# The raw weights of the last stage in eleven buffers in place of five

### What does this kernel compute?

```python
def swiglu_ffn(x, w_gate, w_up, w_down):
    return (jax.nn.silu(x @ w_gate) * (x @ w_up)) @ w_down
...
    y_a = o.reshape(b, s, DN_V).astype(h.dtype) @ dn_w_o
...
    y_b = sg @ gm_w_o

    merged = jax.nn.sigmoid(gate_a) * y_a + jax.nn.sigmoid(gate_b) * y_b
    return merged @ w_out
...
        h = h + 0.5 * swiglu_ffn(rmsnorm(h, ffn1_norm_w[l]), ffn1_w_gate[l], ffn1_w_up[l], ffn1_w_down[l])
        h = h + hybrid_mixer(h, mix_norm_w[l], w_in[l], dn_conv_w[l], dn_a_log[l], dn_dt_bias[l],
                             dn_out_norm_w[l], dn_w_o[l], sgu_norm_w[l], sgu_norm_b[l], sgu_w_s[l],
                             sgu_b[l], gmlp_w_o[l], w_out[l])
        h = h + 0.5 * swiglu_ffn(rmsnorm(h, ffn2_norm_w[l]), ffn2_w_gate[l], ffn2_w_up[l], ffn2_w_down[l])
    return rmsnorm(h, final_norm_w)
```

### What does the change do?

The last stage's raw buffers are eleven: the five of before and six placed over tiles that are dead by then (four in or beside the region of `h`/`sgh` and `qf`, `sgl`, `go`, by their offsets). A list (`RAW_TAIL`) gives the order in which slots take them; it begins with three of the new ones. Each buffer's first load in the last stage waits for the last reader of the tile under it. Split buffers, the order of loads and the work of every engine stay as they were. Some semaphores that nothing used are no longer made (left out below).

```diff
--- before.py
+++ after.py
@@ -46,7 +46,7 @@
 KEPT = NB * KPS
 RMS_EPS, LN_EPS, L2_EPS = 1e-6, 1e-5, 1e-6
 RAW_RING, SPLIT_RING = 3, 3
-RAW_RING_E, SPLIT_RING_E = 5, 4
+RAW_TAIL, SPLIT_RING_E = (5, 6, 7, 3, 4, 0, 1, 2, 8, 9, 10), 4
 
 V_N1, V_NM, V_N2, V_DT, V_AL, V_SBIAS, V_CW = 0, 8, 16, 24, 25, 26, 34
 V_ALL = V_CW + 3 * HEADS * TAPS
@@ -203,20 +203,26 @@
             e_at[0] += 4 * KB
             assert e_at[0] <= DN_AT + DN_SIZE
             return tile(name, [P, DT * P], dt, e_at[0] - 4 * KB)
-        raws += [tail_tile(f"w_raw{s}", f32) for s in range(RAW_RING, RAW_RING_E)]
+        raws += [tail_tile(f"w_raw{s}", f32) for s in range(RAW_RING, RAW_RING + 2)]
+        raws += [tile(f"w_raw{RAW_RING + 2 + j}", [P, DT * P], f32, at) for j, at in enumerate(
+            (H_AT + 4 * KB, H_AT + 8 * KB, HH_AT, H_AT + 12 * KB, HH_AT + 4 * KB, HH_AT + 12 * KB))]
         his += [tail_tile(f"w_hi{s}", f32r) for s in range(SPLIT_RING, SPLIT_RING_E)]
         los += [tail_tile(f"w_lo{s}", f32r) for s in range(SPLIT_RING, SPLIT_RING_E)]
 
-        def ring(n, small, large):
-
-            def buffer(n):
-                return n % small if n < first_tail else (n - first_tail + small) % large
-            before = [m for m in range(max(0, n - 2 * large), n) if buffer(m) == buffer(n)]
+        def raw_buffer(n):
+            return n % RAW_RING if n < first_tail else RAW_TAIL[(n - first_tail) % len(RAW_TAIL)]
+
+        def split_buffer(n):
+            return n % SPLIT_RING if n < first_tail else (n - first_tail + SPLIT_RING) % SPLIT_RING_E
+
+        def ring(n, buffer):
+
+            before = [m for m in range(max(0, n - 2 * len(RAW_TAIL)), n) if buffer(m) == buffer(n)]
             return buffer(n), before[-1] if before else None
         raw_of, split_of, raw_fills, seen = [], [], [], {}
         for n in range(len(plan.kts)):
-            raw_of.append(ring(n, RAW_RING, RAW_RING_E))
-            split_of.append(ring(n, SPLIT_RING, SPLIT_RING_E))
+            raw_of.append(ring(n, raw_buffer))
+            split_of.append(ring(n, split_buffer))
             b = raw_of[n][0]
             seen[b] = seen.get(b, 0) + 1
             raw_fills.append(seen[b])
@@ -275,7 +281,7 @@
         def sem(name):
             return ctx.enter_context(nc.semaphore(name))
 
-        w_loaded = [sem(f"w_loaded{s}") for s in range(RAW_RING_E)]
+        w_loaded = [sem(f"w_loaded{s}") for s in range(len(RAW_TAIL))]
         w_hi_done, w_ready, w_ready_pool, w_used, acc_done = sem("w_hi_done"), sem("w_ready"), sem("w_ready_pool"), sem("w_used"), sem("acc_done")
         x_in = [[sem(f"x_in{p}_{k}") for k in range((DT, 2)[p])] for p in range(HALVES)]
         vec_in, cst_in, rows_in, fw_in = sem("vec_in"), sem("cst_in"), sem("rows_in"), sem("fw_in")
...
@@ -446,7 +452,16 @@
                 if before is not None:
                     sp.wait_ge(*lo_done(before))
                 if n >= first_tail and b >= RAW_RING and before is None:
-                    sp.wait_ge(ds["o"], 2)
+                    if b < RAW_RING + 2:
+                        sp.wait_ge(ds["o"], 2)
+                    elif b < RAW_RING + 4:
+                        sp.wait_ge(pr["mix_read"], NB)
+                    elif b == RAW_RING + 4:
+                        sp.wait_ge(ds["qS"], 2)
+                    elif b < RAW_RING + 7:
+                        sp.wait_ge(pr["yb"], NB)
+                    else:
+                        sp.wait_ge(tl["on"], 2)
                 sp.dma_start(raws[b][:, 0:slot_width(n)], slot_source(n)).then_inc(w_loaded[b], 16)
             sp.wait_ge(out_sem, 16 * NB)
 
```

More of the change, by code:

```diff
@@ L288, in build @@
         l2 = {n: sem(f"l2_{n}") for n in ("sq", "sum", "ln", "inv", "used")}
-        ab = {n: sem(f"ab_{n}") for n in ("z", "act", "dve", "t", "cols", "g", "gv", "gact")}
+        ab = {n: sem(f"ab_{n}") for n in ("z", "act", "dve", "cols", "gv", "gact")}
         ds = {n: sem(f"dn_{n}") for n in (
@@ L293, in build @@
             "S")}
-        pr = {n: sem(f"proj_{n}") for n in ("act", "hT", "bn", "var", "root", "inv", "z", "zw", "zs", "w_st", "gd", "mix",
-                                            "mix_read", "sg", "sgT", "sgh", "sgl", "yb")}
+        pr = {n: sem(f"proj_{n}") for n in ("act", "hT", "bn", "var", "root", "inv", "z", "zw", "zs", "w_st", "gd",
+                                            "mix_read", "sg", "sgh", "sgl", "yb")}
         tl = {n: sem(f"tail_{n}") for n in (
             "o_sq", "o_var", "o_root", "o_inv", "o_n", "on", "oT", "oh", "ol", "ya", "m", "mT", "mh", "ml", "h2", "n2_sq",
-            "n2_var", "n2_root", "n2_inv", "h2T", "x2h", "x2l", "silu", "hid", "hidT", "hh", "hl", "h3", "nf_sq", "nf_var",
+            "n2_var", "n2_root", "n2_inv", "h2T", "x2h", "x2l", "silu", "hid", "hidT", "hh", "hl", "h3", "nf_sq",
             "nf_sum", "nf_root", "nf_inv", "out")}
```

### Where does the old version spend its time?

The page is one execution under the profiler, slowest core; times in us unless marked ns, Lnnn a source line. Parts: engine busy times, 40 slices in busy tenths (PEclk is TensorE's granted clock), DMA queues, the critical chain, the costliest instruction groups (busy, mean ns, idle before and its releaser), DMA issues.

```text
span 1505.7 us, 25771 instructions; the slowest of 8 cores (1483.9 to 1505.7 us)
## 1 busy us (share of the span) xinstructions
PE 1392.0 (92%) x10938; PEld 1131.9 (75%) x10938; DVE 797.1 (53%) x1269; ACT 654.3 (43%) x982; POOL 240.2 (16%) x134
## 2 busy tenths in 40 slices
PE   4999999999999899999999999999779879978997
PEld 3888888888787777877887887777678657756765
DVE  4443444345676754444453455568635173437886
ACT  5232232233476424224423323456334756555775
POOL 1000000000572000000000000233224455640000
PEclk9999999999999999999999999999878768988998
DMA  4333333333422222222222221223123344547896
GB/s 138 114 97 96 98 98 98 98 91 84 155 84 70 84 85 59 83 75 81 71 85 72 71 75 55 76 76 93 57 86 88 112 139 134 162 145 248 286 325 211
DMA packets 47345, 167.76 MB, mean 111 GB/s; under 512 B 5280, under 2 KB 5424, under 8 KB 47232
## 3 DMA queue, kind: packets, MB, share of 16 engines
q1 hardware_dynamic: 45648, 161.04, 35.1%
q0 software_dynamic: 1296, 4.56, 1.0%
q10 hardware_dynamic: 288, 0.52, 0.1%
HBM read 165.58 MB, written 0.52 MB: 110 GB/s over the span
## 4 chain that ended last, share of the span: by engine, by line
PE 78%; DVE 8%; ACT 6%; DMA 5%; issue 2%; POOL 0%; POOLq 0%; SPq 0%; DVEq 0%; ACTq 0%
PE acc L1234 21%; PE acc L1235 20%; PE acc L1236 20%; DMA w_raw<-in_w_gu 2%; DVE w_lo L798 2%; ACT w_hi L515 2%; PE acc L1254 2%; PE acc L1255 2%; PE acc L1256 2%; PE aux L1391 2%; PE aux L1381 1%; PE aux L1433 1%; DMA w_raw<-in_w_dn 1%; DVE dn_TTc L992 1%; PE aux L1341 1%
## 5 line engine op out<-in xcount | busy, mean ns | idle before, releaser
L515 ACT ACTIVATE w_hi<-w_raw 128x1024 fp32r<-128x1024 f32 (+2 forms) x308 | 320.8, 1046 | 668.9 <-PE acc L1236 569.7
L1234 PE MATMUL acc<-xh,w_hi 128*128 128x512 f32 (+2 forms) x1040 | 417.6, 402 | 26.0 <-DVE w_lo L798 13.2
L1235 PE MATMUL acc<-xl,w_hi 128*128 128x512 f32 (+2 forms) x1040 | 405.6, 390 | 0.0
L1236 PE MATMUL acc<-xh,w_lo 128*128 128x512 f32 (+2 forms) x1040 | 405.5, 390 | 0.0
L488 POOL TENSOR_TENSOR w_lo<-w_raw,w_hi 128x1024 fp32r<-128x1024 f32 (+1 forms) x90 | 211.9, 2364 | 1100.7 <-ACT w_hi L515 1100.4
L798 DVE TENSOR_TENSOR w_lo<-w_raw,w_hi 128x1024 fp32r<-128x1024 f32 (+1 forms) x218 | 260.8, 1203 | 78.5 <-ACT w_hi L515 77.5
L1234 PEld LDWEIGHTS acc<-xh,w_hi 128*128 128x128 f32 (+1 forms) x1040 | 200.6, 193 | 72.6 <-issue 19.2
L1236 PEld LDWEIGHTS acc<-xh,w_lo 128*128 128x128 f32 (+1 forms) x1040 | 200.6, 193 | 40.9
L1235 PEld LDWEIGHTS acc<-xl,w_hi 128*128 128x128 f32 (+1 forms) x1040 | 201.0, 193 | 39.9 <-issue 2.8
L1234 PE MATMUL acc<-hh,w_hi 128*128 128x512 f32 x352 | 140.7, 400 | 0.0
L1235 PE MATMUL acc<-hl,w_hi 128*128 128x512 f32 x352 | 138.0, 392 | 0.0
(11 more groups left out here) (287 smaller groups left out, 1701.6 us busy)
## 6 DMA issues: line engine op xcount, KB each, us to landing
w_raw<-in_w_gate SPq DMA_DIRECT2D x44, 512.0 KB, 3.5
w_raw<-in_w_up SPq DMA_DIRECT2D x44, 512.0 KB, 3.5
w_raw<-in_w_gu SPq DMA_DIRECT2D x44, 512.0 KB, 5.6
w_raw<-in_w_mix SPq DMA_DIRECT2D x40, 512.0 KB, 4.0
w_raw<-in_w_down SPq DMA_DIRECT2D x32, 512.0 KB, 3.5
w_raw<-in_w_dn SPq DMA_DIRECT2D x22, 512.0 KB, 5.6
w_raw<-in_w_k SPq DMA_DIRECT2D x16, 512.0 KB, 3.6
w_raw<-in_w_v SPq DMA_DIRECT2D x16, 512.0 KB, 3.6
```

Source lines behind the costliest of these rows:

```text
L515: A(his[b][:, 0:w], raws[r][:, 0:w], ACT.Copy).then_inc(w_hi_done, 1)
L1234: MM(o, hi[:, k, :], a[:, k, part], start=(k == 0), stop=False)
L1235: MM(o, hi[:, k, :], z_[:, k, part], start=False, stop=False)
L1236: last = MM(o, lo[:, k, :], a[:, k, part], start=False, stop=(k == kt - 1))
```

### What were the times without the change?

| what | value |
|---|---|
| time, median of 3 runs | 1509.06 us (1505.3 to 1510.09) |
| the profiled execution: its time | 1507.91 us |
| its span, slowest core (all: 1483.9 to 1505.7) | 1505.7 us |
| TensorE (PE) busy | 1392.0 us, 92% |
| VectorE (DVE) busy | 797.1 us, 53% |
| ScalarE (ACT) busy | 654.3 us, 43% |
| GpSimd (POOL) busy | 240.2 us, 16% |
| loads of `gu2` and `dn2` slots, issue to landing, median | 5.6 us |
| loads of `w_gate`, `w_up`, `w_down` slots, the same | 3.5 us |

### What happened to the run time?

The edit saved 0.86% of the run time.

The kernel with eleven raw buffers took 0.9914 of the time before (95% interval 0.9891 to 0.9938): 1497.13 us median beside 1509.06. The medians count runs in which the cores of one die had a lower granted clock; the ratio leaves such runs out. 0.9914 of 1509.06 us is 1496.1 us, 13.0 us less (9.4 to 16.4 by the interval).

The account below looks back on a forecast made before the run. The prediction took the last stage to be bound by full DMA engines; 6 us from sixty slots and 1.8 us at the start of `ya` made 7.8 us off 1509.06, so 1501.3 us, range 1496.5 to 1507 us.

Parts of the forecast that it names:

- What bounds the stage: Last 165 us: full DMA engines set 1.60 us a slot, while TensorE's own need is 1.36 us plus an estimated 0.1.
- What more buffers do: Before 1400 us: six more slots, about 10 us of transfer, in hand early; no faster DMA engines, lead not used up.
- The size of that term: Dense part of the last stage: sixty slots fall from 1.60 to 1.48 us each, 96 to 89 us, 6 us counted.
- The seventh microsecond: Sixty slots of the last stage: 96 to 89 us gives 7 us, of which the prediction counted 6.
- The start of the stage: First `ya` matmul: about 1.8 us earlier, since `oh` no longer sits behind two splits held up by loads.
- The other side: Last stage: cores slow each other's loads, TensorE's clock drops; 1512 us; chance 0.04 for slower by over 0.3%.

### Why was the prediction right in kind and too small in size?

**The cause.** The kernel took 0.9914 of the time before because eleven buffers let the loads of the last stage's weights run ahead while the DMA engines were not yet full. With five, TensorE went at the pace of the loads from about 1400 us on. Of some 12 us that the traces show, 10.7 are in the stages `gu2` and `dn2`; with eleven buffers that were held to five for the first 28 loads of the stage only 1.8 were left.

**What bounds the stage.** The prediction said that five buffers leave the stage to the DMA engines, and that TensorE alone would be faster. That held. With five buffers and `gu2` and `dn2` loads that bring only half the bytes, with all splits and matmuls done, the two stages took 95.95 us in place of 107.4; with eleven buffers and all bytes, 96.75.

**What more buffers do.** The prediction said that they bring no rate, only a lead of about six transfers gathered before the DMA engines are full, and that this lasts to the end. In the main this held and is the cause of the measured time: with eleven buffers the cores loaded 301.0 GB/s from 1340 to 1410 us in place of 260.4, 5.4 slots of 512 KB or 8.8 us of transfer at 1.62 us each, and `gu2` and `dn2` became 10.7 us shorter. With eight buffers the lead was 2.9 slots and they became 6.2 us shorter. With eleven that were opened only after 28 loads no lead was gathered (0.0 slots); they became 1.8 us shorter, and the whole kernel gained 0.24% in place of 0.86%.

Two parts of it were a little wrong. "No rate": from 1410 to 1460 us, five buffers drew 322.6 GB/s with the DMA engines 98% busy, eleven opened late 333.2 GB/s at 100%. That is 1.6 us of transfer in the 50 us, near the 1.8. Eleven from the start drew 326.9, 0.7 us, so lead and rate together explain 9.5 of the 10.7 us. And the lead did not last to the end on every core: on four of them `dn2` took 31.6 to 32.5 us beside 30.3 on the others, and on one of these ScalarE waited 4.8 us for loads between 1440 and 1480 us.

**The size of that term, the step that failed.** The prediction took sixty slots from 1.60 to 1.48 us each, 7 us, and counted 6 of them. On the core it was read from, `gu2` and `dn2` took 109.0 us. With eleven buffers the slowest core took 95.9, the core of the same number 97.2, which is 11.8 less. The term was off in three places.

- Its "before" was low: the sixty slots behind 1400 us took 97.7 us there (to 1497.7 us, the last group), 1.63 each.
- Its "after" was high. The prediction divided TensorE's busy time from 1420 to 1440 us by its 79 matmuls and got 1.36 us for six, with 0.12 us more by a guess for transposes and their waits (it writes 0.1 and uses 1.48). But six of the 79 were such transposes, 128 columns wide, and the busy time was itself stretched by the stalls: from 1410 to 1460 us it was 1.48 us a slot on that core, transposes included, and 1.42 with half the bytes. By the stages it is the same: with half the bytes `dn2`, which has such transposes only near its start, took 30.3 us for 21.5 slots, 1.41 each, and `gu2` (65.6 us, less 3.2 us of waits for its input's low part at its start) 1.42.
- The seventh microsecond was taken off without a row behind it.

From 1.63 to 1.42 over sixty slots is 12.6 us, a little more than measured, where 6 were forecast. The waits that the guess allowed for were themselves made by late slots: TensorE's waits for `hid`, the hidden values that it transposes, were 4.1 us in seven on the profiled core before, and are gone both with eleven buffers and with half the bytes. VectorE makes `hid` between its splits, and in the kernel before it stood idle for 18.0 us in these stages until late splits of ScalarE's came.

**The start of the stage.** The prediction said 1.8 us, because `oh` (the rounded input of `ya`) is made behind two splits that wait for loads. The gap ahead of `ya` shrank from 8.1 to 7.2 us, so 0.9 us: half the size, since ScalarE's splits then wait for TensorE to free split buffers (4.44 us on the slowest core) before they start. The direction was right, but the cause was not the number of buffers: with five buffers, taken in the order 3, 4, 1, 2, 0, the gap was 7.1 us too. There are 226 slots ahead of the last stage, so with the old order the third `ya` load fell on the buffer of the very last `yb` slot and held two more loads behind it in the queue. Eleven buffers avoid that wait because their list begins with free tiles.

**The other side.** The way to a slower time, loads that disturb each other and a lower clock for a fuller TensorE, did not come. The mean rate of a core rose in both stretches, from 245 to 297.9 GB/s (1340 to 1390 us) and from 322.6 to 326.9 (1410 to 1460 us). In the second the granted clock is 1.00, which is the level of 2.4 GHz, with TensorE busy 50.00 of 50 us, as it was before with 45.28; in the first, where the clock is lower in both kernels, it was 0.88 before and 0.86 after on the profiled cores.

**The sum.** Forecast were 7.8 us, with a range from 1496.5 us; by the traces 10.7 + 0.2 + 0.9 = 11.8 us, and by the ratio 13.0 (9.4 to 16.4), which puts the kernel at 1496.1 us, just under the range, while the median, 1497.13 us, is just inside. The same sum, `gu2` and `dn2` plus the rest, holds for the other runs: eight buffers 6.2 + 1.2 us, 0.9951 expected from the stages and 0.9957 measured; opened late 1.8 + 1.0, 0.9981 and 0.9976; half the bytes 11.5 + 0.2, 0.9922 and 0.9921.

**The gaps on TensorE.** The rule of the Trainium skill (Perfetto Trace Analysis, section Optimization Strategy), that the same gap repeated on the engine that should be full can mean too few buffers, fits the trace: with eleven buffers 45.28 busy of 50 us became 50.00. Five buffers with half the bytes gave 50.00 too, so the gaps alone did not tell a lack of buffers from a lack of rate.

### What carries over to other kernels?

Where the transfer engines are full, more buffers still help if an earlier stretch leaves them air: count the bytes that can be moved forward into it, and weigh one buffer as about one transfer time, up to the number at which the consumer is the limit. To size that, take the consumer's pace from a run in which the transfer is made cheap, not from its busy time plus a guess, because part of that time, and of its waits on other engines, is an echo of the late loads. Count matmuls by shape before you divide. And look at which buffer the first loads of a new ring fall on: in an in-order queue one of them that waits for the youngest old slot holds back all behind it.

### What did the runs show of the hardware?

With the DMA engines 98 to 100% busy in the mean of the eight cores (1410 to 1460 us), a core drew 1 to 3% more with more than five buffers: 322.6 and 320.6 GB/s in the two kernels with five buffers, 331.2 with eight, 333.2 with eleven opened late, 326.9 with eleven from the start. A busy share of 98% was not yet the full rate. The rate did not simply grow with the number of buffers, and why eleven from the start drew less than eight is not shown. The loads themselves took longer from issue to landing: in that stretch 5.7 us (`gu2` and `dn2`, core 5) with five buffers, and 9.7 and 12.3 us (core 2) with eleven.

The same busy share covered quite different rates. Core 2 of after moved 374 GB/s from 1460 to 1480 us at 0.98, where it had 331 at 1.00 from 1420 to 1440 us. So the share tells that transfers are under way, and not how fast they are. The difference goes with the core next to it. Cores 0 and 1 of after from 1465 to 1470 us, each counted from the start of its own span:

```profile
1465.00:1470.00 5.00, 2.89 (x12) 1.75 (x11) 3.35 (x4) 3.15 (x4) 0.00 (x0) 1.00 1.02 419
```

```profile
1465.00:1470.00 5.00, 5.00 (x24) 4.14 (x23) 2.88 (x3) 1.33 (x2) 0.00 (x0) 1.00 0.01 2
```

Cores 2 and 5 moved 419 and 411 GB/s in the same 5 us, with cores 3 and 4 at 7 and 20, and core 7 moved 405 from 1460 to 1465 us with core 6 at 3, while cores 0, 2 and 5, whose neighbours 1, 3 and 4 still loaded, had 352, 324 and 341. From 1410 us on no core of after passed 375 GB/s in such a window while its neighbour (0 and 1, 2 and 3, 4 and 5, 6 and 7) was loading; ahead of that core 3 had 399 and 388 in two of them (1400 to 1410 us) beside a neighbour at 193 and 302, so the neighbour is not all of it. This is read from the traces; no run took a neighbour's loads away. The Trainium skill (Perfetto Trace Analysis, section Roofline) gives 358 GB/s as a core's share of HBM when both cores of a pair load, and about 435 GB/s as the limit of its 16 DMA engines when one loads alone. The traces agree in kind: means of 321 to 333 GB/s with all cores loading, and 405 to 419 in after beside a quiet neighbour; no run here shows the two figures themselves.
